# A two-layer trunk with gathered experts: the first list made head by head, and the first row sums placed inside the second tile's projections

## The chip, the cores and the metric

The kernel runs on one core of a Trainium2 chip. The metric is the device time of one execution in microseconds; lower is better. The five engines are TensorE (PE in the profile, with its weight loads as PEld), VectorE (DVE), ScalarE (ACT), GpSimd (POOL) and SyncE (SP). POOL and SP issue the transfers, and 16 DMA engines carry them.

## The reference, cut to what matters

Two layers over 256 tokens of width 1024. Each layer is a token mixer (gated linear attention in the first, differential attention in the second) and then a channel mixer that looks up experts by product keys:

```
qry    = (x_blk @ w_query).reshape(T, 8, 2, 128)
scores = einsum('thpd,hpnd->thpn', qry, sub_keys)
top_s, top_i = top_k(scores, 16)                    # per head and per half of the key
cand_s = top_s[:, :, 0, :, None] + top_s[:, :, 1, None, :]
best_s, best_pos = top_k(cand_s.reshape(T, 8, 256), 16)
idx    = take_along_axis(cand_i, best_pos)          # 16 experts per head and token
gate   = softmax(best_s)
act    = gelu(einsum('thkd,td->thk', expert_u[idx], x_blk))
out    = einsum('thk,thkd->td', gate * act, expert_v[idx])
```

All is float32. A token has 8 heads x 16 picks = 128 experts in each layer, and of each expert a row of 1024 numbers of `expert_u` and one of `expert_v` are read.

## The kernel before, in words

The tokens are two tiles of 128, so with two layers there are four passes of 128 picks each: 512 "pairs". Pair n is one indirect transfer on POOL's queue (L326) that gathers, for each of the 128 tokens of the tile, the u row and the v row of that token's pick: 128 x 2048 float32, 1.05 MB. VectorE then takes the dot product of the u rows with the tokens (`dot`, L1370), ScalarE makes gelu(dot) x gate and a diagonal matrix of it (`expert_weights`: L874, L879, L888), and TensorE multiplies that diagonal with the v rows into two PSUM banks (`expert_sum`, L528: two matmuls of 128x512). The end of `expert_sum(n)` frees the buffer of pair n (semaphore `v_used`), and POOL waits for it before it gathers into that buffer again.

All engines follow one clock of "ticks" that is only an order of work, written out by hand: tick t stands for pair t. `at(t)` on an engine's program emits what falls due before tick t: on DVE the dot of pair t - 4, on ACT the weights of a group of pairs, on PE the sums whose entry of `SUM_T` is below t. Nothing else times them; each engine runs its program in order and waits on semaphores.

Nine buffers hold the pairs of the first two passes: `EARLY` = spare, raw0, raw1, arena 6144, arena 4096, and four in `work`, in turn. The `work` buffers hold the weights of the first layer's output projection until that has run for both tiles (`rows("out", 0)` to `rows("out", 3)`, L408): the gather into work0 waits for the third piece of it (`out_done` 3), that into work2 for the fourth. `LATE` is the order of buffers in the second layer.

A list is 32 picks (two heads) of 128 tokens. `search(tile, b)` on DVE makes it out of the scores, in some forty steps that each wait for the one before: top 16 of each half, sums of the two (256 candidates per head), top 16 of these, and the row numbers; its last instruction (L1474) raises `listed`, and POOL waits for `listed` at every 32nd pair. The first list is made before the first layer's mixer has been finished for the second tile. On PE its query is `first_query`, which runs inside the fourth v projection (`rows("v", 3, ...)`); its scores are `scores(0, 0)`.

Between the first list and tick 16 PE's program is: the rest of the v and r projections, the second tile's attention output `gla_out(1)` (L457, L461, waits for the state that DVE's `gla_state(2)`, L1161, makes), `query(0, 1)` (L501), `o_transposes(1)` (L477), `scores(0, 1)` (L516), `rows("out", 2)`, `rows("out", 3)`, and then `query(0, 2)` with the first sums in it. SyncE loads weights; its four loads of the query weights (2 MB each) fall into the same stretch.

Of the kernel before, what the change touches and what calls it, by code (L numbers as in the profile page):

```python
# [18 lines left out]
P = 128  # L19
D = 1024  # L20
# [41 lines left out]
SEARCH = [0, 6, 28, 50, 66, 84, 100, 112] + [t + SEARCH_T + PAIR_T * b for t in BASE for b in range(LISTS)]  # L62
# [48 lines left out]
EARLY = ("spare", "raw0", "raw1", 6144, 4096, "work0", "work1", "work2", "work3")  # L111
# [15 lines left out]
HOME, TURNS, BEFORE = homes()  # L127


def trunk_kernel(nc, x, positions, norm_mix, norm_ffn, norm_final,  # L130
# [7 lines left out]
    with ctx:  # L138
# [141 lines left out]
        def _(pool):  # L280
# [31 lines left out]
            for n in range(ROWS):  # L312
                if n % LIST == 0:
                    pool.wait_ge(S("listed"), n // LIST + 1)
                if n == EARLY.index(4096):
# [7 lines left out]
                if BEFORE[n] >= 0:  # L323
                    pool.wait_ge(S("v_used"), BEFORE[n] + 1)
# [8 lines left out]
        def _(pe):  # L333
# [58 lines left out]
            def rows(kind, n, beside={}):  # L392
# [12 lines left out]
                for k in range(KD):  # L405
                    if kind == "out":
# [61 lines left out]
            def o_transposes(m):  # L468

                if m:  # L470
                    pe.wait_ge(S("states_ready"), 3)
                else:
                    pe.wait_ge(S("aT_ready"), NT)
                for k in range(KD):
                    if k % 4 == 0:
                        pe.wait_ge(S("o_ready"), 2 * m + k // 4 + 1)
                    last = nc.tensor.transpose(bank_all[:, k * P:(k + 1) * P], ar(A_R + m * D + k * P, P), ident[:])  # L477
# [13 lines left out]
            def query(m, b, beside=None):  # L491
# [16 lines left out]
            def scores(m, b):  # L508
# [3 lines left out]
                if n == 0:  # L512
                    pe.wait_ge(S("keys_loaded"), 16)
# [6 lines left out]
            def expert_sum(n):  # L520
# [4 lines left out]
                pe.wait_ge(S("diag_ready"), n + 1)  # L525
                wait_landed(pe, n)
                for half in range(2):
                    last = nc.tensor.matmul(bank(2 * (tile % NT) + half),  # L528
                                            diags[:, n % DIAGS * P:(n % DIAGS + 1) * P],
# [6 lines left out]
            def at(t):  # L536

                nonlocal summed
                while summed < ROWS and SUM_T[summed] < int(t):
                    expert_sum(summed)  # L540
# [140 lines left out]
            def first_query():  # L681
                hn2_transposes(0)
                query(0, 0)
# [15 lines left out]
            rows("v", 3, {0: lambda: gla_kv(1), 3: first_query, 4: lambda: scores(0, 0)})  # L699
# [5 lines left out]
            rows("out", 2)  # L705
            rows("out", 3)
# [17 lines left out]
        def _(act):  # L724
# [54 lines left out]
            def query_out(n):  # L779
                if n:  # L780
                    act.wait_ge(S("scores_done"), n)
                unit_out("query", n, ar(A_QRY, 512))

            def scores_out(n):
                if n == 0:
                    act.wait_ge(S("states_ready"), 2)
                if n >= 4:
                    act.wait_ge(S("listed"), n - 3)
                unit_out("scores", n, scores_of(n % 4))

# [43 lines left out]
            def o_turned(m, ks):  # L834

                for k in ks:
                    act.wait_ge(S("o_transposed"), 2 * m + k // 4 + 1)
                    A(hnT[:, m, k, :], bank_all[:, k * P:(k + 1) * P], ACT.Copy,
# [30 lines left out]
            def expert_weights(g):  # L869
# [11 lines left out]
                for n in range(first, first + size):  # L881
                    o = n % PICKS
                    if n == 0:
                        act.wait_ge(S("gla_o_done"), NT)
                    if n >= DIAGS:
                        act.wait_ge(S("v_used"), n - DIAGS + 1)
                    act.wait_ge(S("weighted"), n + 1)
                    A(diags[:, n % DIAGS * P:(n % DIAGS + 1) * P], ident[:], ACT.Copy, scale=weights[:, o:o + 1]  # L888
# [129 lines left out]
            query_out(0)  # L1018
            scores_out(0)
# [37 lines left out]
        def _(dve):  # L1057
# [315 lines left out]

            ticks = settled = 0

            def at(t):

                nonlocal ticks, settled
                while ticks < int(t):
# [6 lines left out]
                    if ticks == HN2_T:  # L1386
                        hn2_rows(1)
# [206 lines left out]
```

## Time and profile before

| | us |
|---|---|
| median of 3 runs (lowest, highest) | 1594.83 (1593.88, 1595.12) |
| the profiled execution's own time | 1594.89 |
| its span in the profile | 1593.1 |
| busy in the span: PE / PEld | 1368.5 / 678.9 |
| busy: DVE / ACT / POOL | 955.3 / 539.8 / 568.1 |
| mean granted TensorE clock | 0.965 |
| moved by DMA | 619.33 MB |

The span is the stretch from the first to the last instruction that the profiler saw. Busy times are sums over instructions; a matmul's end is modelled, so PE's busy time overlaps a little with itself. In float32 a matmul appears as two entries in the counts of the profile.

### The profile page before, as it was taken

Reading aid. Unit: us, or ns where it says so; the run is one execution under the profiler, and the core shown is the slowest. Engines: PE = TensorE matmul, PEld = TensorE weight load, DVE = VectorE, ACT = ScalarE, POOL = GpSimd, SP = SyncE. Lnnn points to the kernel's source line nnn. Section 1 sums busy time; section 2 is a strip of 40 time slices with the busy share of each in tenths; the row PEclk is TensorE's granted clock in tenths of the full one; section 3 lists DMA queues with packets and bytes.
Section 4 is the critical chain, followed back from the end, with each engine's and each line's share of the span. In section 5 each row is a group of like instructions: output and inputs, shape, how many; then the busy total and the mean of one; then the engine's idle time right before and its main releaser. Section 6 shows DMA issues by size and latency. Waiting matters only on the chain.

```text
span 1593.1 us, 14572 instructions
## 1 busy us (share of the span) xinstructions
PE 1368.5 (86%) x4153; PEld 678.9 (43%) x4153; DVE 955.3 (60%) x2393; ACT 539.8 (34%) x1655; POOL 568.1 (36%) x532
## 2 busy tenths in 40 slices
PE   7899999899876999879998699788899887777776
PEld 6546555445432443334465344343355432332232
DVE  2325767887784434663567766575447787544544
ACT  2321432323223223661423413465232323332322
POOL 1001354443353433443343333244354343333330
PEclk9999999999998999899999899899999999999999
DMA  8316899999999999999999999999999999999995
GB/s 355 140 53 236 323 420 421 421 421 421 421 421 416 422 422 421 419 399 410 421 420 421 415 420 421 412 415 385 423 420 421 421 420 422 422 421 421 422 421 224
DMA packets 84869, 619.33 MB, mean 389 GB/s; under 512 B 10228, under 2 KB 10264, under 8 KB 11192
## 3 DMA queue, kind: packets, MB, share of 16 engines
q0 software_dynamic: 74768, 551.65, 83.7%
q1 hardware_dynamic: 9648, 66.72, 10.3%
q8 instruction: 34, 0.56, 0.1%
q14 instruction: 43, 0.35, 0.1%
q10 hardware_dynamic: 376, 0.05, 0.0%
HBM read 617.34 MB, written 1.05 MB: 388 GB/s over the span
## 4 chain that ended last, share of the span: by engine, by line
PE 44%; DMA 38%; ACT 7%; DVE 7%; issue 3%; POOL 0%; SPq 0%; ACTq 0%; POOLq 0%; DVEq 0%
PE banks L528 27%; DMA arena<-in_peer_uv_dram,hnT 26%; PE banks L552 6%; DMA spare<-in_peer_uv_dram,hnT 5%; PE banks L408 5%; PE banks L673 2%; DVE arena L1370 2%; DMA raw<-in_peer_uv_dram,hnT 2%; DMA rt<-in_diff_lambda_k_dram 2%; DMA work<-in_peer_uv_dram,hnT 2%; PE banks L501 2%; ACT g_e L888 2%; ACT hnT L879 1%; DVE spare L1370 1%; ACT hnT L874 1%
## 5 line engine op out<-in xcount | busy, mean ns | idle before, releaser
L528 PE MATMUL banks<-arena,g_e 128*128 128x512 f32 x1192 | 581.4, 621 | 131.7 <-ACT g_e L888 130.7
L326 POOL DMA_INDIRECT arena<-in_peer_uv_dram,hnT x298 | 323.6, 1086 | 505.1 <-PE banks L528 498.4
L528 PEld LDWEIGHTS banks<-arena,g_e 128*128 128x128 f32 x1192 | 220.1, 196 | 407.4 <-issue 213.7
L1370 DVE CUSTOM_DVE_ANT_0 arena<-arena,hrows 128x1024 f32<-128x1024 f32 x208 | 252.6, 1222 | 151.8 <-DMA arena<-in_peer_uv_dram,hnT 151.8
L874 ACT ACTIVATE hnT<-hnT 128x2 f32<-128x2 f32 (+1 forms) x240 | 48.7, 203 | 694.5 <-DVE hnT L1370 694.4
L528 PE MATMUL banks<-raw,g_e 128*128 128x512 f32 x420 | 203.2, 616 | 33.2 <-ACT g_e L888 29.1
L888 ACT ACTIVATE g_e<-ident,hnT 128x128 f32<-128x128 f32 x512 | 175.6, 393 | 0.0
L326 POOL DMA_INDIRECT raw<-in_peer_uv_dram,hnT x105 | 115.6, 1101 | 161.7 <-PE banks L528 158.9
L1370 DVE CUSTOM_DVE_ANT_0 arena<-arena,banks 128x1024 f32<-128x1024 f32 x90 | 109.6, 1219 | 83.6 <-DMA arena<-in_peer_uv_dram,hnT 83.6
L326 POOL DMA_INDIRECT spare<-in_peer_uv_dram,hnT x53 | 62.0, 1171 | 213.9 <-DVE hnT L1474 133.0
L528 PEld LDWEIGHTS banks<-raw,g_e 128*128 128x128 f32 x420 | 77.6, 196 | 126.8 <-issue 84.7
L879 ACT ACTIVATE hnT<-hnT,arena 128x1 f32<-128x1 f32 x512 | 121.4, 286 | 27.6 <-DVE arena L1486 4.5
L1370 DVE CUSTOM_DVE_ANT_0 raw<-raw,hrows 128x1024 f32<-128x1024 f32 x79 | 96.2, 1222 | 53.3 <-DMA raw<-in_peer_uv_dram,hnT 53.1
L528 PE MATMUL banks<-work,g_e 128*128 128x512 f32 x224 | 110.8, 624 | 19.8 <-ACT g_e L888 19.6
L552 PE MATMUL banks<-arena,work 128*128 128x512 f32 x256 | 125.2, 597 | 0.0
L528 PE MATMUL banks<-spare,g_e 128*128 128x512 f32 x212 | 101.0, 599 | 5.5 <-ACT g_e L888 5.5
L326 POOL DMA_INDIRECT work<-in_peer_uv_dram,hnT x56 | 60.5, 1081 | 107.0 <-PE banks L528 82.6
L1370 DVE CUSTOM_DVE_ANT_0 work<-work,hrows 128x1024 f32<-128x1024 f32 x56 | 68.6, 1225 | 44.3 <-DMA work<-in_peer_uv_dram,hnT 44.1
L501 PEld LDWEIGHTS banks<-arena 128*128 128x128 f32 x512 | 70.4, 191 | 39.9 <-issue 39.9
L673 PEld LDWEIGHTS banks<-work,arena 128*128 128x128 f32 x512 | 70.0, 192 | 37.7 <-issue 37.7
L552 PEld LDWEIGHTS banks<-arena,work 128*128 128x128 f32 x256 | 49.2, 192 | 63.0 <-issue 61.6
L501 PE MATMUL banks<-arena 128*128 128x128 f32 x512 | 71.2, 275 | 0.8 <-issue 0.8
(214 smaller groups left out, 1242.0 us busy)
## 6 DMA issues: line engine op xcount, KB each, us to landing
arena<-in_diff_in_dram SPq DMA_DIRECT2D x24, 1024.0 KB, 9.3
arena<-in_peer_query_dram SPq DMA_DIRECT2D x16, 1024.0 KB, 9.8
arena<-in_gla_in_dram POOLq DMA_DIRECT2D x5, 2048.0 KB, 23.4
arena<-in_peer_query_dram SPq DMA_DIRECT2D x4, 2048.0 KB, 8.0
arena<-in_diff_out_dram SPq DMA_DIRECT2D x8, 1024.0 KB, 9.2
arena<-in_peer_uv_dram,hnT POOLq DMA_INDIRECT x298, 16.6
work<-in_gla_out_dram POOLq DMA_DIRECT2D x2, 2048.0 KB, 41.4
arena<-in_gla_in_dram SPq DMA_DIRECT2D x2, 1024.0 KB, 8.4
```

The lines of the kernel that those rows point to most:

```text
L326: pool.indirect_dma_start(pair(n), None, table, bass.IndirectOffsetOnAxis(ap=places[:, o:o + 1].bitcast(u32), axis=0)).then_inc(S(f"pair_l ...
L408: last = nc.tensor.matmul(dst, hnT[:, m, k, :], w[:, k * 512:(k + 1) * 512], start=(k == 0), stop=(k == KD - 1))
L501: last = nc.tensor.matmul(dst[:, g * P:(g + 1) * P], ar(A_WQ + b * WBLK + k * 512 + g * P, P), ar(A_HN + m * D + k * P, P), start=(k == 0) ...
L528: last = nc.tensor.matmul(bank(2 * (tile % NT) + half), diags[:, n % DIAGS * P:(n % DIAGS + 1) * P], v_row(n)[:, half * 512:(half + 1) * 512],
L552: last = nc.tensor.matmul(dst, x1(X_T, k * P, P), ar(A_HALF[halves % 4] + k % (KD // 2) * 512, 512), start=(k == 0), stop=(k == KD - 1))
L673: last = nc.tensor.matmul(bank(4 + b)[:, g * P:(g + 1) * P], ar(w, P), x1(X_T, k * P, P), start=(k == 0), stop=(k == KD - 1))
L874: A(acts[:, o:o + size], dots[:, o:o + size], ACT.Gelu).then_inc(S("gelu_done"), 1)
L879: A(weights[:, o:o + 1], acts[:, o:o + 1], ACT.Copy, scale=ar(A_GG + o, 1)).then_inc(S("weighted"), 1)
L888: A(diags[:, n % DIAGS * P:(n % DIAGS + 1) * P], ident[:], ACT.Copy, scale=weights[:, o:o + 1]).then_inc(S("diag_ready"), 1)
L1370: V.tensor_tensor_reduce(out=u_row(n), in0=u_row(n), in1=normed, scale=1.0, scalar=0.0, op0=ALU.mult, op1=ALU.add, accum_out=dots[:, o:o + ...
```

## The change

It does four things. The first list is split into its two heads: `first_query`, `first_scores` and `first_search` each run once per head, on half the columns, and POOL waits for the first head only (`first_listed`) before pair 0, and for the second (`listed`) at pair 16. The first ten pairs use the five buffers outside `work` twice (`FIRST`), and only then come the four `work` buffers. The first sums are placed inside `query(0, 1)` and the two output projections of the second tile (`SUMS_T`, `OUT2_T`, `paced`), instead of behind them, and the ticks of the later queries and of `search(0, 1)` to `(0, 3)` move to suit. `ADDED` is the list of pairs whose row would be added by DVE; it is empty, so `SUMMED` is all pairs and `summed_to(n)` is n + 1: every sum stays on PE. `o_transposes(1)` writes to banks 2 and 3 instead of 0 and 1, which now hold sums.

```diff
-SEARCH = [0, 6, 28, 50, 66, 84, 100, 112] + ...
-GATE_LAG, SETTLE_FIRST = 4, 8
-ADD_T, HN2_T = (8, 10), 12
-QUERY_T, QUERY_TICKS = {2: 10, 3: 22, 4: 38, 5: 56, 6: 74, 7: 90}, 14
-TURN2_T = 16
+SEARCH = [0, 11, 30, 52, 66, 84, 100, 112] + ...
+GATE_LAG, SETTLE_FIRST = 4, 4
+SUMS_T, OUT2_T = 6, 9
+ADD_T, HN2_T = (14, 18), 20
+QUERY_T, QUERY_TICKS = {2: 17, 3: 25, 4: 40, 5: 57, 6: 74, 7: 90}, 14
+TURN2_T = 23
...
-EARLY = ("spare", "raw0", "raw1", 6144, 4096, "work0", "work1", "work2", "work3")
+FIRST = ("spare", "raw0", "raw1", 6144, 4096)
+EARLY = ("work0", "work1", "work2", "work3", "spare", "raw0", "raw1", 6144, 4096)
...
-        at = EARLY[n % len(EARLY)] if n < SLOTS else LATE[(n - SLOTS) % len(LATE)]
+        if n < 2 * len(FIRST):
+            at = FIRST[n % len(FIRST)]
+        elif n < SLOTS:
+            at = EARLY[(n - 2 * len(FIRST)) % len(EARLY)]
+        else:
+            at = LATE[(n - SLOTS) % len(LATE)]
...
+ADDED = []
+SUMMED = [n for n in range(ROWS) if n not in ADDED]
...
-                if n % LIST == 0:
+                if n == 0:
+                    pool.wait_ge(S("first_listed"), 1)
+                elif n == TOPK:
+                    pool.wait_ge(S("listed"), 1)
+                elif n % LIST == 0:
                     pool.wait_ge(S("listed"), n // LIST + 1)
...
-                if n == EARLY.index("work0"):
+                if n == 2 * len(FIRST) + EARLY.index("work0"):
                     pool.wait_ge(S("out_done"), 3)
-                if n == EARLY.index("work2"):
+                if n == 2 * len(FIRST) + EARLY.index("work2"):
                     pool.wait_ge(S("out_done"), 4)
...
                 for k in range(KD):
+                    if paced is not None:
+                        at(paced + (k + 1) / 2)
                     if kind == "out":
...
+                        if n == 1:
+                            at(SUMS_T + 3 * (KD * g + k + 1) / (4 * KD))
...
+            def first_head():
                 hn2_transposes(0)
-                query(0, 0)
+                unit("query", 0)
+                first_query(0)
+
+            def second_head():
+                unit("scores", 0)
+                first_scores(0)
+                first_query(1)
...
-            rows("v", 3, {0: lambda: gla_kv(1), 3: first_query, 4: lambda: scores(0, 0)})
+            rows("v", 3, {0: lambda: gla_kv(1), 3: first_head, 4: second_head, 5: lambda: first_scores(1)})
...
-            rows("out", 2)
-            rows("out", 3)
+            rows("out", 2, paced=OUT2_T)
+            rows("out", 3, paced=OUT2_T + KD // 2)
...
             r_out(3)
+            at(1)
             o_squares(1)
             o_root(1)
+            at(SUMS_T + 2)
             query_out(1)
+            at(SUMS_T + 3)
             o_turned(1, range(KD))
...
-            search(0, 0)
+            first_search(0)
             gla_state(2)
+            first_search(1)
+            at(SUMS_T)
             o_rows(1)
```

`first_search(j)` is the body of `search` for one head:

```python
two_rounds((2 * j, 2 * j + 1), lambda i: sc[:, i * NK:(i + 1) * NK], A_TS, A_TI)
...
two_rounds((j,), lambda i: cand, A_BS, A_BP)
...
V.tensor_tensor(places[:, c:c + TOPK].bitcast(i32), ar(A_IJ, TOPK), ar(A_IJ + TOPK, TOPK),
                ALU.add).then_inc(S(("first_listed", "listed")[j]), 1)
```

On POOL's queue, from the first gather on, the kernel before has these rows (L326 is the gather; the buffer is the name ahead of the arrow, `arena` for both 6144 and 4096):

```order
L326 DMA spare<-in_peer_uv_dram,hnT 128x2048 [waits listed]
L326 DMA raw<-in_peer_uv_dram,hnT 128x2048 x2
L326 DMA arena<-in_peer_uv_dram,hnT 128x2048
L326 DMA arena<-in_peer_uv_dram,hnT 128x2048 [waits kv_done]
L326 DMA work<-in_peer_uv_dram,hnT 128x2048 [waits out_done]
L326 DMA work<-in_peer_uv_dram,hnT 128x2048
L326 DMA work<-in_peer_uv_dram,hnT 128x2048 [waits out_done]
L326 DMA work<-in_peer_uv_dram,hnT 128x2048
L326 DMA spare<-in_peer_uv_dram,hnT 128x2048 [waits v_used]
```

The changed kernel has these in the same place (L350 is the gather now):

```order
L350 DMA spare<-in_peer_uv_dram,hnT 128x2048 [waits first_listed]
L350 DMA raw<-in_peer_uv_dram,hnT 128x2048 x2
L350 DMA arena<-in_peer_uv_dram,hnT 128x2048
L350 DMA arena<-in_peer_uv_dram,hnT 128x2048 [waits kv_done]
L350 DMA spare<-in_peer_uv_dram,hnT 128x2048 [waits v_used]
L350 DMA raw<-in_peer_uv_dram,hnT 128x2048 [waits v_used] x2
L350 DMA arena<-in_peer_uv_dram,hnT 128x2048 [waits v_used] x2
L350 DMA work<-in_peer_uv_dram,hnT 128x2048 [waits out_done]
L350 DMA work<-in_peer_uv_dram,hnT 128x2048
L350 DMA work<-in_peer_uv_dram,hnT 128x2048 [waits out_done]
L350 DMA work<-in_peer_uv_dram,hnT 128x2048
L350 DMA spare<-in_peer_uv_dram,hnT 128x2048 [waits v_used]
```

Pairs 5 to 9 now wait for the sums of pairs 0 to 4, and the two waits for the output projection stand ahead of pairs 10 and 12 instead of 5 and 7.

On PE, from `query(0, 1)` to the first matmuls of the third output projection, the kernel before has no sum (L501 is the query, L477 the transposes, L516 the scores, L408 the projection):

```order
L501 MATMUL banks<-arena 128x128 [waits query_out,hn2T_ready,wq_loaded1]
L501 MATMUL banks<-arena 128x128 x31
L477 MATMUL banks<-ident,arena 128x128 [waits o_ready,states_ready]
L477 MATMUL banks<-ident,arena 128x128 x3
L477 MATMUL banks<-ident,arena 128x128 [waits o_ready]
L477 MATMUL banks<-ident,arena 128x128 x3
L516 MATMUL banks<-arena 128x128 [waits scores_out,query_out]
L516 MATMUL banks<-arena 128x128 x3
L408 MATMUL banks<-work,hnT 128x512 [waits oT_low,r_out]
```

The changed kernel starts the same stretch so (L528 is the query now and L556 the sum of a pair):

```order
L528 MATMUL banks<-arena 128x128 [waits query_out,hn2T_ready,wq_loaded1]
L528 MATMUL banks<-arena 128x128 x9
L556 MATMUL banks<-spare,g_e 128x512 [waits pair_loaded_spare,diag_ready,states_ready]
L556 MATMUL banks<-spare,g_e 128x512
L528 MATMUL banks<-arena 128x128 x11
L556 MATMUL banks<-raw,g_e 128x512 [waits pair_loaded_raw0,diag_ready]
L556 MATMUL banks<-raw,g_e 128x512
L528 MATMUL banks<-arena 128x128 x10
L556 MATMUL banks<-raw,g_e 128x512 [waits pair_loaded_raw1,diag_ready]
L556 MATMUL banks<-raw,g_e 128x512
L528 MATMUL banks<-arena 128x128
```

The sum of pair 0 stands behind the tenth matmul of the query. Sums 3 to 6 follow inside the third output projection, with the last of its eight matmuls behind sum 6, and sums 7 to 10 inside the fourth, with its last matmul behind sum 10.

On ACT the kernel before has, from the last r projection's eviction (L765) on:

```order
L765 ACTIVATE arena<-banks 128x512 [waits r_done] x2
L825 ACTIVATE arena,stat<-banks 128x256 [waits gla_o_done]
L825 ACTIVATE arena,stat<-banks 128x256 x3
L831 ACT_TABLE_LOAD
L737 ACTIVATE stat<-stat 128x4 [waits mean_ready]
L765 ACTIVATE arena<-banks 128x512 [waits query_done,scores_done]
L838 ACTIVATE hnT<-banks,gains 128x128 [waits o_transposed] x8
L765 ACTIVATE arena<-banks 128x512 [waits scores_done]
```

The changed kernel has there (L822 the eviction, L932 the Exp of the gates and its table, L892 the squares, L794 the root, L942 the gelu):

```order
L822 ACTIVATE arena<-banks 128x512 [waits r_done] x2
L932 ACT_TABLE_LOAD
L932 ACTIVATE arena<-arena 128x32 [waits gate_args]
L933 ACT_TABLE_LOAD
L892 ACTIVATE arena,stat<-banks 128x256 [waits gla_o_done]
L892 ACTIVATE arena,stat<-banks 128x256 x3
L898 ACT_TABLE_LOAD
L794 ACTIVATE stat<-stat 128x4 [waits mean_ready]
L942 ACT_TABLE_LOAD
L942 ACTIVATE hnT<-hnT 128x2 [waits u_dotted]
L947 ACTIVATE hnT<-hnT,arena 128x1 [waits gelu_done,settled]
L958 ACTIVATE g_e<-ident,hnT 128x128 [waits weighted,gla_o_done]
```

The gates' Exp with two table loads now stands ahead of the squares, and the first gelu behind the root with a load of its own; the diagonal of pair 0 (L958) comes after all of it.

## Rows read from the trace of the kernel before

**Rows 1.** The page, part 2: GB/s moved in 40 equal slices

```profile
GB/s 355 140 53 236 323 420 421 421 421 421 421 421 416 422 422 421 419 399 410 421 420 421 415 420 421 412 415 385 423 420 421 421 420 422 422 421 421 422 421 224
```

**Rows 2.** Waits: engine, line, waited for: us in total, times, longest

```profile
DVE arena L1370 <- DMA arena<-in_peer_uv_dram,hnT: 235.4, 192, 3.7
```

**Rows 3.** Windows: busy per engine (entries), granted PE clock, DMA share, GB/s

```profile
147.00:165.00 18.00, 18.00 (x114) 12.76 (x114) 6.21 (x18) 8.13 (x23) 3.04 (x4) 1.00 0.97 403
165.00:178.00 13.00, 13.00 (x32) 5.79 (x31) 9.08 (x40) 4.96 (x17) 3.85 (x4) 1.00 0.44 162
178.00:500.00 322.00, 281.04 (x940) 147.28 (x938) 244.81 (x663) 99.51 (x335) 138.80 (x125) 0.97 1.01 420
500.00:515.00 15.00, 10.12 (x19) 4.01 (x20) 10.30 (x22) 7.34 (x19) 8.13 (x7) 0.89 1.00 404
```

**Rows 4.** Timeline of POOL: start, us, operation, idle before it and releaser

```profile
144.95 0.99 POOL L326 DMA_INDIRECT spare<-in_peer_uv_dram,hnT  x1 [132.96 <-DVE hnT L1474]
...
169.34 1.42 POOL L326 DMA_INDIRECT work<-in_peer_uv_dram,hnT  x1 [18.39 <-PE banks L408]
...
176.20 1.32 POOL L326 DMA_INDIRECT work<-in_peer_uv_dram,hnT  x1 [4.20 <-PE banks L408]
...
503.84 0.94 POOL L326 DMA_INDIRECT spare<-in_peer_uv_dram,hnT  x1 [22.85 <-PE banks L528]
```

**Rows 5.** Source L326, window 140 to 215: issue to landing of its transfers

```profile
DMA to landing us min/median/max: 5.9/10.1/16.0
```

**Rows 6.** Timeline of DVE: first list, o_rows(1), and two dots

```profile
128.78 0.88 DVE L1414 MAX8 arena<-arena 128x8 f32<-128x128 f32 x4 [8.49 <-ACT arena L765]
...
144.49 0.19 DVE L1474 TENSOR_TENSOR hnT<-arena 128x32 int32<-128x32 f32 x1
...
156.86 0.18 DVE L1075 RECIPROCAL stat<-stat 128x4 f32<-128x4 f32 x1 [1.42 <-ACT stat L737]
...
159.27 1.21 DVE L1370 CUSTOM_DVE_ANT_0 spare<-spare,hrows 128x1024 f32<-128x1024 f32 x1
...
175.49 1.23 DVE L1370 CUSTOM_DVE_ANT_0 work<-work,hrows 128x1024 f32<-128x1024 f32 x1 [3.63 <-DMA work<-in_peer_uv_dram,hnT]
```

**Rows 7.** Timeline of PE, first query to the first sums

```profile
118.82 7.38 PE L501 MATMUL banks<-arena 128*128 128x128 f32 x64 [0.83 <-issue]
126.04 1.02 PE L408 MATMUL banks<-arena,hnT 128*128 128x512 f32 x2
...
146.34 0.67 PE L457 MATMUL banks<-arena 128*128 128x256 f32 x2 [1.58 <-issue]
...
152.98 7.31 PE L501 MATMUL banks<-arena 128*128 128x128 f32 x64
160.13 1.04 PE L477 MATMUL banks<-ident,arena 128*128 128x128 f32 x8
...
162.03 13.90 PE L408 MATMUL banks<-work,hnT 128*128 128x512 f32 x32
175.77 1.88 PE L528 MATMUL banks<-spare,g_e 128*128 128x512 f32 x4
177.48 3.60 PE L528 MATMUL banks<-raw,g_e 128*128 128x512 f32 x8
```

**Rows 8.** Timeline of ACT, 153 to 178 us

```profile
153.18 0.60 ACT L765 ACTIVATE arena<-banks 128x512 f32<-128x512 f32 x1 [12.94 <-PE banks L408]
...
155.26 1.28 ACT L831 ACT_TABLE_LOAD   x1
156.55 0.20 ACT L737 ACTIVATE stat<-stat 128x4 f32<-128x4 f32 x1
...
164.85 0.23 ACT L864 ACTIVATE arena<-arena 128x32 f32<-128x32 f32 x1
...
177.44 0.68 ACT L888 ACTIVATE g_e<-ident,hnT 128x128 f32<-128x128 f32 x2
```

**Rows 9.** Timeline of PE, window 484 to 494: two sums after a wait

```profile
490.68 3.78 PE L528 MATMUL banks<-work,g_e 128*128 128x512 f32 x4 [5.62 <-ACT g_e L888]
```

More of the change, by code:

```diff
@@ L127, with summed_to, added_to @@
 HOME, TURNS, BEFORE = homes()
+ADDED = []
+SUMMED = [n for n in range(ROWS) if n not in ADDED]
+def summed_to(n):
+    return sum(k <= n for k in SUMMED)
+def added_to(n):
+    return sum(k <= n for k in ADDED)
 def trunk_kernel(nc, x, positions, norm_mix, norm_ffn, norm_final,
@@ L468, in o_transposes @@
             def o_transposes(m):
[L470 to L472 removed]
+                if m == 0:
                     pe.wait_ge(S("aT_ready"), NT)
@@ L539, in at @@
                 while summed < ROWS and SUM_T[summed] < int(t):
-                    expert_sum(summed)
+                    if summed not in ADDED:
+                        expert_sum(summed)
                     summed += 1
@@ L678, in query1, with first_query, first_scores @@
                 halves += 2
-            def first_query():
-                hn2_transposes(0)
-                query(0, 0)
+            def first_query(half):
+                pe.wait_ge(S("wq_loaded0"), 16)
+                pe.wait_ge(S("hn2T_ready"), 2)
+                dst = bank(unit_bank("query", 0))
+                for g in (2 * half, 2 * half + 1):
+                    for k in range(KD):
+                        last = nc.tensor.matmul(dst[:, g * P:(g + 1) * P], ar(A_WQ + k * 512 + g * P, P),
+                                                ar(A_HN + k * P, P), start=(k == 0), stop=(k == KD - 1))
+                last.then_inc(S(("query0_half_done", "query_done")[half]), 1)
+            def first_scores(half):
+                pe.wait_ge(S(("query0_half_out", "query_out")[half]), 1)
+                if half == 0:
+                    pe.wait_ge(S("keys_loaded"), 16)
+                dst = bank(unit_bank("scores", 0))
+                for g in (2 * half, 2 * half + 1):
+                    last = nc.tensor.matmul(dst[:, g * P:(g + 1) * P], ar(A_QRY + g * P, P),
+                                            ar(A_KEYT + g * P, P), start=True, stop=True)
+                last.then_inc(S(("scores0_half_done", "scores_done")[half]), 1)
+            def first_head():
+                hn2_transposes(0)
+                unit("query", 0)
[4 more added lines that the diff above has]
+                first_query(1)
             hx_transposes()
@@ L1372, in dot, with added @@
                                        ).then_inc(S("u_dotted"), 1)
+            def added(n):
+                if added_to(n) > 1:
+                    dve.wait_ge(S("v_added"), added_to(n) - 1)
+                dve.wait_ge(S("weighted"), n + 1)
+                o = n % PICKS
+                V.scalar_tensor_tensor(out=h[:, 0, :], in0=v_row(n), scalar=weights[:, o:o + 1], in1=h[:, 0, :],
+                                       op0=ALU.mult, op1=ALU.add).then_inc(S("v_added"), 1)
             ticks = settled = 0
@@ L1387, in at @@
                         hn2_rows(1)
+                    for n in ADDED:
+                        if SUM_T[n] == ticks:
+                            added(n)
                     while settled < TILES * LISTS and max(needed_at(settled) + GATE_LAG, SETTLE_FIRST) <= ticks:
@@ L1490, in add_experts @@
                 m = tile % NT
-                dve.wait_ge(S("v_used"), (tile + 1) * SLOTS)
+                dve.wait_ge(S("v_used"), summed_to((tile + 1) * SLOTS - 1))
+                if tile == 0 and ADDED:
+                    dve.wait_ge(S("v_added"), len(ADDED))
                 for half in range(2):
```

104 lines of the change are left out of this document (83 added, 21 removed).

## The prediction, made before the changed kernel was run

> **What bounds the kernel now.** I read the page's slices first. From the sixth slice to the last but one the transfers run at 412 to 423 GB/s in nearly every slice, the lowest being 385 and 399; only the first five slices, the first 200 us, are far below [rows 1]. So the whole expert part is bound by its transfers, and a pair costs its transfer: 128 x 2048 x 4 bytes = 1.049 MB at 421 GB/s = 2.49 us. The waits agree: the dots wait for landings, 192 times and 235 us for the arena buffers alone [rows 2]. PE being busy for 86% of the span says little, since it waits for transfers too.
>
> What remains to be won or lost is the time at which that stream becomes unbroken, and how many pairs have been fetched by then. The windows give it: between 147 and 165 us the engines are full with the first five pairs and a query block, between 165 and 178 they are used for 0.44 of the time, and from 178 on they stay at 1.01 to 500 us [rows 3]. The timeline of POOL says why. Pairs 0 to 4 are issued from 144.95, when the list is done; pair 5 (work0) waits 18.39 us for the third output projection and goes at 169.34, and pair 7 (work2) waits for the fourth and goes at 176.20 [rows 4]. After that POOL no longer starves the transfers. So the end of the kernel hangs on one event: **pair 7 is issued at 176.20 with seven pairs behind it**, and 505 pairs follow at the rate of the engines. If the unbroken stream starts at another time and with another number of pairs behind it, the end moves by the difference of times less 2.49 us per extra pair.
>
> **The first list by heads.** The first half of the query ends after half of 126.04 - 118.82 = 7.22 us, so the matmul behind it starts at 122.43, not 126.04 [rows 7]. The search started 2.74 us after that point [rows 6, 7]; with two score matmuls and half-size evictions I take 2.35, so DVE starts at 124.8. A whole list took 144.49 + 0.19 - 128.78 = 15.9 us [rows 6]. One head has as many dependent steps on half the columns: between 7.95 (all of it scales) and 15.9 (none does), and I take 9, since most rows of it are large ones. The first head is done at 133.8 and pair 0 goes at about 134.1, 10.9 us earlier. Two heads cost some 18 us for 15.9; the second ends near 147, under waits.
>
> What does the lead bring? Only pairs 0 to 4 can use it, since pair 5 now waits for the sum of pair 0. It moves five transfers into a stretch that was half empty, and by itself brings nothing that outlasts pair 5. There is one gain for PE: `gla_state(2)` now stands between the heads, so `gla_out(1)` finds its state ready and loses its wait of 1.58 us [rows 7]. All that follows on PE and ACT starts 1.58 earlier.
>
> **The first sum.** PE starts `query(0, 1)` at 152.98 - 1.58 = 151.40 and runs ten matmuls of (160.13 - 152.98) / 32 = 0.223 us [rows 7], so it stands at sum 0 at 153.6. Sum 0 needs its diagonal from ACT. ACT evicts the last r piece at 153.18 - 1.58 = 151.60. Eviction and squares take 155.26 - 153.18 = 2.08 [rows 8]. The change puts the gates' Exp in here with two table loads, 2 x 1.29 + 0.25 = 2.83 [rows 8]: that makes 156.51. The root's load and the root take 1.29 + 0.20 [rows 8]: 158.00. Gelu needs a load again, 1.29: 159.29. From the end of a dot (175.49 + 1.23) to the start of the diagonals is 0.72, and the first diagonal is half of 0.68 [rows 6, 8]: 160.35. Dots 0 and 1 are no obstacle, as DVE is free from 147. So **PE waits 6.7 us**, where before it had no wait in this stretch. Queued behind sum 0 on PE are the rest of the query, both output projections and ten more sums, and on POOL pair 5 and all after it.
>
> After such a wait PE starts slowly: two matmuls of a sum that came after 5.62 us of waiting took 3.78 us against 1.88 [rows 7, 9], and the granted clock fell below 1 around there (0.89 over 500 to 515 us [rows 3]). I add 1.9 once.
>
> **To the end of the fourth projection.** PE then has 22 query matmuls, 4.9; transposes and scores, 162.03 - 160.13 = 1.9; sixteen projection matmuls, 175.77 - 162.03 = 13.7; and eleven sums (0 to 10) of 177.48 - 175.77 = 1.71, together 18.8 [rows 7]. That is 39.4, and from 160.35 with the 1.9 it ends at 201.6. The third projection ends before the last eight matmuls and four sums, 13.7 earlier: 187.9 (169.3 before). I checked sum 10 against its data: pairs 10 and 11 are issued from 188.3, the first is dotted 175.49 - 169.34 = 6.15 later [rows 4, 6] and the second 2.49 behind it at 197.0; dot, gelu, weights and diagonal (1.23 + 0.72 + 0.34) give 199.3, while PE comes to sum 10 at 199.0. So 0.3 more: 201.9. The pairs before have more room: pair 7, which sum 6 waits for, is weighted some 5 us before PE asks.
>
> POOL issued pair 7 0.43 us after the fourth projection's end [rows 4, 7]; now it issues pair 12 at 202.3. The buffers of pairs 14 to 19 are free by then, so eight pairs, 20 us of transfers, go out in one burst and the stream is unbroken from there.
>
> **The sum.** The event is 202.3 - 176.20 = 26.1 us later, with twelve pairs behind it and not seven: 5 x 2.49 = 12.45. That is +13.7. Put in another way: between pair 4 and pair 12 seven transfers (17 us) are spread over more than 40 us, at the pace at which PE works through sum and projection, 1.71 + 2 x 0.86 = 3.4 us a pair against the 2.49 of a transfer.
>
> **What is given back.** At the end of the first layer the order of buffers changes phase: the first LATE pair in spare (133) waited for sum 126 and left POOL idle for 22.85 us [rows 4]; the transfers fell to 404 GB/s for 15 us after that [rows 3], which is 15 x 17/421 = 0.6 us lost. Now its predecessor is pair 122, so the 0.6 comes back. The moved ticks of later queries and searches cost nothing: the transfers hide them, and each list is still due before its 32nd pair. Were that cover gone, a late list would stop POOL for the missing part of its 15.9 us. Everything after tick 24 is in the same order, so a stream that is 13 us late stays so.
>
> **Total:** 1594.89 (the profiled execution; the median is 1594.83, no different) + 13.7 - 0.6 = 1608.0.
>
> **Where a rule and a row differ.** Four table loads stand ahead of the first diagonal. The root started 1.29 us after its load [rows 8], with nothing between. The Trainium skill, in "ScalarE: Activation LUTs", section "What ACT_TABLE_LOAD costs", puts a drain of about 1.38 us on top of each switch, 2.66 in all. By that rule the four switches would hold PE 4 x 1.38 = 5.5 us longer, an estimate from that page, and the result would be near 1613.5. The rows show the load alone, and my sum goes by them.
>
> **Rivals.**
> (a) *The wait at sum 0 is absent or short*, because ACT is through earlier or the clock does not fall. Then PE runs 153.6 + 39.4 = 193.0 without a stop, pair 12 goes at 193.5, 17.3 - 12.45 = +4.8, less 0.6: 1599.1. Against it: the ACT rows add up in program order and none can be skipped. This is also the floor of my mechanism.
> (b) *More waits*: the landings in this stretch take the median of 10.1 us from issue and not 5.9 [rows 5], so that sum 10 waits 4 us longer: 1612. For it: bursts of pairs share the engines. Against: here the engines are half empty.
> (c) *The lead carries through*, the other side: the unbroken stream starts with the first list, and all 512 pairs come 10.9 us earlier: 1594.9 - 10.9 - 0.6 = 1583.4. It decides if pair 12 is issued before 176.20 + 12.45 = 188.65, so the projection and eleven sums must end at 188.2. With PE's 39.4 us of work after 153.6 that is 4.8 us too early even without one wait; it would take sums overlapped with projections at much less than 1.71 us.
> (d) *No change*: the hole before is merely traded for an equal one, pair 12 issued between 186 and 192. It needs both no wait and cheaper sums.
>
> **How the numbers follow.** The main line (PE waits 5 to 8 us, 1604 to 1611) has 0.60; (a) and what lies between it and the main line 0.17; (b) and beyond 0.09, of which the drain has 0.02; (c) 0.08; (d) 0.06. About 0.2%, 3 us, is what can be told from no change here. Slower is then 0.60 + 0.17 + 0.09 = 0.86, same 0.06, faster 0.08. The range runs from the bottom of (a), 1598, to just above (b), 1613.
>
> **What would show it.** In the trace after: pair 0 issued near 134; PE idle some 6.7 us before the first sum, released by ACT's diagonal, with four table loads before that; the fourth projection's end near 202 and eight gathers in a burst behind it; DMA share well under 0.6 between 160 and 202 and 1.01 after; dots of the same pair about 13 us later than before from pair 20 on. I would be wrong if the gathers of pairs 5 to 9 went out at 2.5 us intervals, or if the transfers later in the kernel, which are not at 421 everywhere, closed their own gaps and took the delay up.

## The result and the profile after

| | before | after |
|---|---|---|
| median of 4 runs (lowest, highest), us | 1594.36 (1593.33, 1595.12) | 1608.39 (1607.13, 1608.51) |
| span of the profiled execution, us | 1593.1 | 1606.7 |
| busy PE / DVE / ACT, us | 1368.5 / 955.3 / 539.8 | 1371.7 / 958.5 / 542.0 |
| moved by DMA, MB | 619.33 | 619.33 |

The ratio after to before is 1.0087, 95% interval [1.0069, 1.0104]: slower by 14.0 us, where 13.1 were forecast. The two profiled executions are 13.6 us apart (spans 1606.7 and 1593.1).

The work is the same and so are the bytes. The page's slices show where the time is; this row answers to [rows 1]:

```profile
GB/s 354 136 53 287 184 377 421 421 421 421 421 420 422 419 421 422 418 400 402 421 421 421 422 418 421 422 418 380 417 421 421 421 421 421 421 422 421 421 421 226
```

The fourth slice moved more than before (287 against 236 GB/s), which is the earlier first head; the fifth and sixth moved less (184 and 377 against 323 and 420). From the seventh on the two rows are alike. The same in windows that answer to [rows 3] (from and to, length, busy time and entries of PE, PEld, DVE, ACT, POOL, granted clock, DMA share, GB/s):

```profile
147.00:165.00 18.00, 11.16 (x49) 6.70 (x48) 8.84 (x22) 10.29 (x25) 0.95 (x1) 0.81 0.73 308
165.00:178.00 13.00, 13.00 (x70) 8.96 (x69) 3.34 (x8) 4.31 (x15) 2.59 (x3) 1.00 0.71 243
178.00:205.00 27.00, 26.71 (x73) 12.50 (x72) 11.42 (x41) 3.83 (x15) 4.92 (x6) 1.00 0.47 161
205.00:515.00 310.00, 265.46 (x885) 140.19 (x884) 236.54 (x649) 96.88 (x321) 133.39 (x123) 0.96 1.01 420
500.00:515.00 15.00, 6.78 (x9) 2.86 (x10) 3.70 (x6) 2.57 (x10) 2.16 (x3) 0.69 1.02 423
```

The engines were full from 178 us on before; now they are at 0.47 between 178 and 205 and full from there. PE is busy in that window (26.71 of 27 us), so it sets the pace.

One window over the whole stretch gives the loss in bytes, first before and then after:

```profile
130.00:205.00 75.00, 73.42 (x300) 41.99 (x299) 54.54 (x176) 26.41 (x72) 22.57 (x20) 1.00 0.83 329
130.00:205.00 75.00, 67.87 (x238) 36.00 (x237) 37.88 (x126) 20.91 (x58) 13.23 (x14) 0.95 0.68 254
```

By 205 us the changed kernel has moved 75 GB/s x 75 us = 5.6 MB less, and at 421 GB/s that is 13.4 us.

The timeline of POOL says which gather waited for what (start, us, operation, idle before it and its releaser), and answers to [rows 4]:

```profile
134.23 0.99 POOL L350 DMA_INDIRECT spare<-in_peer_uv_dram,hnT  x1 [121.97 <-DVE hnT L1614]
...
164.05 0.95 POOL L350 DMA_INDIRECT spare<-in_peer_uv_dram,hnT  x1 [23.82 <-PE banks L556]
168.63 0.94 POOL L350 DMA_INDIRECT raw<-in_peer_uv_dram,hnT  x1 [3.63 <-PE banks L556]
...
180.72 0.94 POOL L350 DMA_INDIRECT arena<-in_peer_uv_dram,hnT  x1 [2.50 <-PE banks L556]
188.45 0.94 POOL L350 DMA_INDIRECT work<-in_peer_uv_dram,hnT  x1 [6.79 <-PE banks L434]
...
202.74 0.94 POOL L350 DMA_INDIRECT work<-in_peer_uv_dram,hnT  x1 [12.11 <-PE banks L434]
```

Pair 0 goes 10.7 us earlier than before. Then POOL waits 23.82 us for the sum of pair 0, gets pairs 5 to 9 out at some 4 us each, and pair 12 at 202.74. The eight pairs behind it, the last at 213.44, go out in a row with no wait but the issue's own 0.3 us.

PE in the same stretch, which answers to [rows 7]; L483 is the attention output, L528 the query, L556 the sum of a pair, L434 the projection:

```profile
144.23 0.59 PE L483 MATMUL banks<-arena 128*128 128x256 f32 x2
...
150.79 2.39 PE L528 MATMUL banks<-arena 128*128 128x128 f32 x20
160.03 3.75 PE L556 MATMUL banks<-spare,g_e 128*128 128x512 f32 x4 [6.84 <-issue]
163.57 3.07 PE L528 MATMUL banks<-arena 128*128 128x128 f32 x22
166.48 1.88 PE L556 MATMUL banks<-raw,g_e 128*128 128x512 f32 x4
...
199.62 1.98 PE L556 MATMUL banks<-work,g_e 128*128 128x512 f32 x4 [0.29 <-ACT g_e L958]
201.44 1.02 PE L434 MATMUL banks<-work,hnT 128*128 128x512 f32 x2
202.30 1.72 PE L528 MATMUL banks<-arena 128*128 128x128 f32 x14
```

The attention output (L483) no longer has a wait ahead of it. PE stands 6.84 us before sum 0; the profile puts it down to "issue", but the ACT timeline, which answers to [rows 8], shows what was late:

```profile
150.99 0.60 ACT L822 ACTIVATE arena<-banks 128x512 f32<-128x512 f32 x1 [11.12 <-PE banks L434]
151.61 1.28 ACT L932 ACT_TABLE_LOAD   x1
152.90 0.23 ACT L932 ACTIVATE arena<-arena 128x32 f32<-128x32 f32 x1
153.15 1.28 ACT L933 ACT_TABLE_LOAD   x1
154.44 0.39 ACT L892 ACTIVATE arena<-banks 128x256 f32<-128x256 f32 x1
...
156.03 1.28 ACT L898 ACT_TABLE_LOAD   x1
157.32 0.21 ACT L794 ACTIVATE stat<-stat 128x4 f32<-128x4 f32 x1
157.55 1.28 ACT L942 ACT_TABLE_LOAD   x1
158.84 0.20 ACT L942 ACTIVATE hnT<-hnT 128x2 f32<-128x2 f32 x1
...
159.53 0.69 ACT L958 ACTIVATE g_e<-ident,hnT 128x128 f32<-128x128 f32 x2
```

ACT works with next to no gap from 150.99 to the first diagonal, with four table loads in it, and sum 0 starts 0.5 us after that diagonal's start. Behind the wait PE is slow. This window shows the granted clock (the last number but two) behind the wait in the changed kernel:

```profile
160.00:162.00 2.00, 1.97 (x3) 0.97 (x4) 2.00 (x4) 0.22 (x1) 0.00 (x0) 0.50 0.10 41
```

0.50 is the lower of the clock's two levels, 1.2 of 2.4 GHz. It is 0.50 to 163.5, 0.66 from there to 165, and 1.00 behind that.

### The profile page after: what moved, and what is told of

The parts are those of the page before. It is cut to its first block, busy times and chain, and to the rows that moved or that the text cites. A ratio compares the mean times of both kernels' runs of the same rounds, so it can differ in the third digit from the quotient of the medians.

```text
span 1606.7 us, 14590 instructions
## 1 busy us (share of the span) xinstructions
PE 1371.7 (85%) x4153; PEld 679.9 (42%) x4153; DVE 958.5 (60%) x2407; ACT 542.0 (34%) x1658; POOL 552.5 (34%) x532
## 2 busy tenths in 40 slices
DMA packets 84869, 619.33 MB, mean 385 GB/s; under 512 B 10228, under 2 KB 10264, under 8 KB 11192
## 4 chain that ended last, share of the span: by engine, by line
PE 41%; DMA 40%; ACT 7%; DVE 6%; issue 4%; POOL 0%; SPq 0%; ACTq 0%; POOLq 0%; DVEq 0%
DMA arena<-in_peer_uv_dram,hnT 32%; PE banks L556 25%; PE banks L581 5%; PE banks L434 4%; DMA raw<-in_peer_uv_dram,hnT 4%; DVE arena L1445 3%; PE banks L702 2%; DMA rt<-in_diff_lambda_k_dram 2%; DMA work<-in_peer_uv_dram,hnT 2%; ACT g_e L958 2%; ACT hnT L947 1%; PE banks L528 1%; ACT hnT L942 1%; ACT L794 0%; ACT L995 0%
## 5 line engine op out<-in xcount | busy, mean ns | idle before, releaser
L556 PE MATMUL banks<-arena,g_e 128*128 128x512 f32 x1200 | 582.9, 619 | 127.6 <-ACT g_e L958 126.5
L350 POOL DMA_INDIRECT arena<-in_peer_uv_dram,hnT x300 | 322.5, 1075 | 529.1 <-PE banks L556 522.0
L556 PEld LDWEIGHTS banks<-arena,g_e 128*128 128x128 f32 x1200 | 220.8, 196 | 403.5 <-issue 214.5
L942 ACT ACTIVATE hnT<-hnT 128x2 f32<-128x2 f32 (+1 forms) x240 | 48.8, 203 | 709.4 <-DVE hnT L1445 709.0
L556 PE MATMUL banks<-raw,g_e 128*128 128x512 f32 x424 | 208.1, 622 | 35.5 <-ACT g_e L958 31.5
L958 ACT ACTIVATE g_e<-ident,hnT 128x128 f32<-128x128 f32 x512 | 175.7, 393 | 0.6 <-ACT hnT L947 0.6
L350 POOL DMA_INDIRECT raw<-in_peer_uv_dram,hnT x106 | 112.0, 1056 | 179.6 <-PE banks L556 171.2
L556 PEld LDWEIGHTS banks<-raw,g_e 128*128 128x128 f32 x424 | 78.3, 197 | 128.9 <-issue 78.2
L350 POOL DMA_INDIRECT spare<-in_peer_uv_dram,hnT x53 | 56.5, 1067 | 219.5 <-DVE hnT L1614 122.0
L556 PE MATMUL banks<-work,g_e 128*128 128x512 f32 x212 | 104.6, 624 | 19.6 <-ACT g_e L958 19.3
L556 PE MATMUL banks<-spare,g_e 128*128 128x512 f32 x212 | 104.0, 614 | 16.5 <-ACT g_e L958 9.7
L1445 DVE CUSTOM_DVE_ANT_0 work<-work,hrows 128x1024 f32<-128x1024 f32 x53 | 64.8, 1223 | 36.4 <-DMA work<-in_peer_uv_dram,hnT 36.4
L350 POOL DMA_INDIRECT work<-in_peer_uv_dram,hnT x53 | 54.9, 1037 | 88.6 <-PE banks L556 67.6
L528 PEld LDWEIGHTS banks<-arena 128*128 128x128 f32 x448 | 65.3, 196 | 41.3 <-issue 41.3
L974 ACT ACTIVATE work<-banks 128x512 f32<-128x512 f32 (+3 forms) x44 | 23.4, 532 | 141.4 <-PE banks L581 60.5
```

The costliest lines, as they stand in the source:

```text
L350: pool.indirect_dma_start(pair(n), None, table, bass.IndirectOffsetOnAxis(ap=places[:, o:o + 1].bitcast(u32), axis=0)).then_inc(S(f"pair_l ...
L528: last = nc.tensor.matmul(dst[:, g * P:(g + 1) * P], ar(A_WQ + b * WBLK + k * 512 + g * P, P), ar(A_HN + m * D + k * P, P), start=(k == 0) ...
L556: last = nc.tensor.matmul(bank(2 * (tile % NT) + half), diags[:, slot * P:(slot + 1) * P], v_row(n)[:, half * 512:(half + 1) * 512], start ...
L942: A(acts[:, o:o + size], dots[:, o:o + size], ACT.Gelu).then_inc(S("gelu_done"), 1)
L958: A(diags[:, turn % DIAGS * P:(turn % DIAGS + 1) * P], ident[:], ACT.Copy, scale=weights[:, o:o + 1]).then_inc(S("diag_ready"), 1)
L974: A(dst, src, ACT.Copy, scale=scale).then_inc(S(done), 1)
```

## The experiments

Eight kernels were run, four at a time, each four with the kernel before among them (its median 1594.47 and 1594.06). The changed kernel was not run again beside them, so a difference to its 1608.39 is less sure than one to the kernel before.

**The list by heads alone.** The kernel before, with `first_query`, `first_scores` and `first_search` as in the change; the buffers, the ticks and the places of the sums are those of before. The edit is shown against the changed kernel, as in all that follow, and cut:

```diff
-QUERY_T, QUERY_TICKS = {2: 17, 3: 25, 4: 40, 5: 57, 6: 74, 7: 90}, 14
+QUERY_T, QUERY_TICKS = {2: 10, 3: 22, 4: 38, 5: 56, 6: 74, 7: 90}, 14
...
-EARLY = ("work0", "work1", "work2", "work3", "spare", "raw0", "raw1", 6144, 4096)
+EARLY = ("spare", "raw0", "raw1", 6144, 4096, "work0", "work1", "work2", "work3")
...
-            rows("out", 2, paced=OUT2_T)
+            rows("out", 2, paced=None)
```

> The kernel before with only the first list split by heads; buffers, ticks and the order on PE are those of before. If the end hangs on pair 7's issue (my account), the lead of pair 0 (some 11 us) is lost at pair 5, and only the 1.6 us that PE gains at the second tile's attention output remain: 1593.2 us, pair 7 issued at 174.6. If the lead carries through (rival c), about 1583.5.

Measured: 1592.38 us (1590.25 to 1593.24), ratio to before 0.9985 [0.9976, 0.9995]: 2.1 us faster. The rows of POOL:

```profile
135.29 0.99 POOL L348 DMA_INDIRECT spare<-in_peer_uv_dram,hnT  x1 [123.28 <-DVE hnT L1607]
...
175.08 1.17 POOL L348 DMA_INDIRECT work<-in_peer_uv_dram,hnT  x1 [4.21 <-PE banks L432]
```

Pair 0 is issued 9.7 us earlier than before and pair 7 only 1.1. The lead does not carry through.

Two traces can't be laid on each other to the tenth of a us. The first 90 us, in which all these kernels have the same work, do not take the same time in every execution. The first tile's output projections, which stand ahead of the first list, start here in the kernel before, the changed one and this one:

```profile
97.67 13.90 PE L408 MATMUL banks<-work,hnT 128*128 128x512 f32 x32
97.35 13.90 PE L434 MATMUL banks<-work,hnT 128*128 128x512 f32 x32
98.42 13.90 PE L432 MATMUL banks<-work,hnT 128*128 128x512 f32 x32
```

Over all ten traces that start lies between 96.36 and 98.66. Counted from it, pair 0 of this kernel goes 10.4 us earlier than before and pair 7 goes 1.9 earlier, which fits the 2.1 that was measured.

**The whole list, with all the rest of the change.**

```diff
-                if n == 0:
-                    pool.wait_ge(S("first_listed"), 1)
-                elif n == TOPK:
-                    pool.wait_ge(S("listed"), 1)
-                elif n % LIST == 0:
+                if n % LIST == 0:
...
-            first_search(0)
-            gla_state(2)
-            first_search(1)
+            search(0, 0)
+            gla_state(2)
```

> The changed kernel with the first list made whole again; the sums stay inside the projections and the buffers in their new order. My account: the slowdown is all in the second part, so about 1608.4 + 1.6 = 1610, with pair 0 at 145 and pair 5 near 165.6. If the split into heads were part of the loss, this would be clearly under 1608.

Measured: 1611.54 us (1610.40 to 1613.93), ratio 1.0112 [1.0093, 1.0131]. The split is worth about 3 us in the changed kernel, and no part of the loss. My figure of 1.6 was short: sum 0 is 2.0 us later (162.00 against 160.03), and the slow clock holds longer behind it, 3.70 against 3.07 us for the next eleven query matmuls (the granted clock is still 0.50 from 165.5 to 167.0):

```profile
162.00 3.75 PE L554 MATMUL banks<-spare,g_e 128*128 128x512 f32 x4 [6.84 <-issue]
165.55 3.70 PE L524 MATMUL banks<-arena 128*128 128x128 f32 x22
```

**The order of buffers without the mixing.** The changed kernel with the sums, ticks and ACT's order of before:

```diff
-QUERY_T, QUERY_TICKS = {2: 17, 3: 25, 4: 40, 5: 57, 6: 74, 7: 90}, 14
+QUERY_T, QUERY_TICKS = {2: 10, 3: 22, 4: 38, 5: 56, 6: 74, 7: 90}, 14
...
-                        if n == 1:
-                            at(SUMS_T + 3 * (KD * g + k + 1) / (4 * KD))
...
-            rows("out", 2, paced=OUT2_T)
-            rows("out", 3, paced=OUT2_T + KD // 2)
+            rows("out", 2, paced=None)
+            rows("out", 3, paced=None)
```

It differs from the kernel with the heads alone in the order of buffers and nothing else (the two waits for the output projection move with it).

> The changed kernel with its split list and its new order of buffers, but with the sums and ticks where they were before, behind both projections. It tells the two halves of the change apart. My account: pair 5 waits for sum 0 at about 174.6 and goes near 175.5, pairs 6 to 8 follow at 1.72 us and the work buffers at once, so the stream is unbroken from near 178 with five pairs behind it where it was seven: 2 x 2.49 later, 1599. If the new order of buffers alone were the loss, it would be near 1608; if the mixing alone, near 1593.

Measured: 1599.26 us (1598.23 to 1599.98), ratio 1.0031 [1.0018, 1.0044]. Pair 5 waits 35.51 us and is issued at 175.77, with the engines at 0.07 of their time between 165 and 178, and full soon after:

```profile
175.77 0.94 POOL L350 DMA_INDIRECT spare<-in_peer_uv_dram,hnT  x1 [35.51 <-PE banks L554]
```

```profile
165.00:178.00 13.00, 13.00 (x32) 5.79 (x31) 4.64 (x20) 2.24 (x9) 1.45 (x2) 1.00 0.07 11
178.00:200.00 22.00, 17.20 (x82) 11.44 (x81) 16.15 (x47) 7.74 (x20) 9.45 (x10) 0.92 0.98 378
```

So the order of buffers costs 6.9 us (1599.26 against 1592.38 for the heads alone, the single difference). The mixing, with the ticks and ACT's order that come with it, costs 9.1 more, though it was to fill just this hole. It fills it with five pairs, and pushes the end of the projections, on which everything else waits, from 173.6 to 202.3.

**The weights ahead of the squares.** On ACT, the Exp goes into an idle stretch and the first group ahead of `o_squares(1)`:

```diff
             r_out(2)
+            at(1)
+            act.preload_act_table(ACT.Silu)
             r_out(3)
-            at(1)
+            at(6)
             o_squares(1)
```

> The changed kernel with the gates' Exp on ScalarE put between the last two r evictions and the first group's weights ahead of the squares. My account: TensorE's wait at sum 0 falls from 6.8 to about 1 us, the slow clock behind it goes, a wait of 1.4 us appears at sum 2, so the end comes 7 us earlier: 1601.5. If the wait at sum 0 did not matter (another bound, such as the landings, sets the fourth projection's end), no change: 1608.

Measured: 1600.83 us (1599.71 to 1602.67), ratio 1.0042 [1.0028, 1.0057]. That is 7.6 us less than the changed kernel. PE's waits stand at sums 0 and 2, where they were expected (0.81 at sum 2, where 1.4 were expected, and 0.69 at sum 10), and sum 0 takes next to its normal time:

```profile
154.26 1.96 PE L556 MATMUL banks<-spare,g_e 128*128 128x512 f32 x4 [0.90 <-issue]
156.06 2.62 PE L528 MATMUL banks<-arena 128*128 128x128 f32 x22
...
163.43 1.98 PE L556 MATMUL banks<-raw,g_e 128*128 128x512 f32 x4 [0.81 <-ACT g_e L958]
```

With 2.4 us of waits left it is still slower than before, by 6.4 us. This is close to the floor that rival (a) gave.

With this run the loss can be taken apart. The heads give 2.1 us, the order of buffers costs 6.9, the sums inside the query and the projections cost 1.6 more (1600.83 against 1599.26), and the wait that ACT's order puts ahead of sum 0, with the slow clock behind it, costs 7.6. Together that is 13.9. So the mixing itself is nearly an even trade once the five pairs use the small buffers first; half of the loss is the new place of the Exp and the first weights on ACT. The 1.6 is a difference between kernels of different groups of runs and could be 1 us off.

**A warm wait.** The first quarter of `query(0, 1)` is computed four times over, so that PE works through most of its wait:

```diff
+                    for k in list(range(KD)) * (3 if n == 1 and g == 0 else 0):
+                        nc.tensor.matmul(dst[:, 0:P], ar(A_WQ + b * WBLK + k * 512, P),
+                                         ar(A_HN + m * D + k * P, P), start=(k == 0), stop=(k == KD - 1))
```

> The changed kernel with the first quarter of the second query computed four times over on TensorE (24 more matmuls of 0.22 us, into the same place), so that TensorE waits some 1.5 us at sum 0 and not 6.8. My account: only the slow clock behind the wait goes, sum 0 takes 1.9 and not 3.75 us and the query matmuls behind it 0.45 us less, so 2.3 us earlier: 1606. If the clock's fall had another cause than the wait, sum 0 stays at 3.75 us and the time at 1608 or above.

Measured: 1605.70 us (1604.93 to 1606.68), ratio 1.0074 [1.0057, 1.0091]; 2.7 us below the changed kernel's 1608.39, or 2.4 if each is taken against the kernel before that ran beside it (11.6 and 14.0 above it). The size is less sure than the rows:

```profile
155.16 2.40 PE L531 MATMUL banks<-arena 128*128 128x128 f32 x20
159.04 1.96 PE L559 MATMUL banks<-spare,g_e 128*128 128x512 f32 x4 [1.48 <-issue]
160.83 2.62 PE L531 MATMUL banks<-arena 128*128 128x128 f32 x22
```

Sum 0 takes 1.96 us instead of 3.75, and the matmuls behind it 2.62 instead of 3.07. The granted clock is 1.00 from 159 to 165. The wait's cost in clock is 1.8 + 0.45 us.

**The first rows added on VectorE.** Pairs 0 to 10 go into `ADDED`, and the sum that starts the banks is the first one left:

```diff
-ADDED = []
+ADDED = list(range(11))
...
-                                            start=(n % SLOTS == 0), stop=(n % SLOTS == SLOTS - 1))
+                                            start=(n == FIRST_OF[tile]), stop=(n % SLOTS == SLOTS - 1))
```

> The changed kernel with the rows of pairs 0 to 10 added on VectorE (the list ADDED holds them), so no sum stands inside the query and the two projections on TensorE; only where a sum starts its banks is changed beside it. My account: the fourth projection ends near 172 and pairs 5 to 9 are released by VectorE at some 2.4 us a pair from 161.5 on, so about twelve pairs are out by 176 where the kernel before had seven: near 1584. If the loss came from the two waits for the output projection standing later in POOL's queue and not from TensorE's sums, it would stay near 1600 or above.

Measured: 1589.84 us (1587.81 to 1590.98), ratio 0.9966 [0.9955, 0.9976]. Faster than before, so the two waits for the output projection, later in POOL's queue, are no loss in themselves; it is 6 us short of what I expected. The rows say why:

```profile
164.83 2.08 PE L542 MATMUL banks<-arena 128*128 128x128 f32 x8 [4.11 <-ACT arena L823]
166.69 15.89 PE L435 MATMUL banks<-work,hnT 128*128 128x512 f32 x32
182.42 1.72 PE L529 MATMUL banks<-arena 128*128 128x128 f32 x14
```

PE waits 4.11 us for ACT to evict the query, because the weights of pairs 2 and 3, whose dots end at 163.4, stand ahead of that eviction in ACT's program. The wait slows the clock again (granted 0.50 from 164.8 to 169, and 15.89 us of projections where they took 13.90 before), and the fourth projection ends at 182.4, not at 172. I had moved the sums off PE and overlooked that ACT's order still had them in it.

**Both remedies together.** As the last one, with ACT's order mended and rows 0 and 1 added ahead of `o_rows(1)`; and a second kernel with only pairs 0 to 4 on VectorE and the other sums behind the projections:

```diff
             r_out(2)
+            at(1)
+            act.preload_act_table(ACT.Silu)
             r_out(3)
-            at(1)
+            at(SUMS_T)
             o_squares(1)
             o_root(1)
-            at(SUMS_T + 2)
             query_out(1)
-            at(SUMS_T + 3)
...
-                        if SUM_T[n] == ticks:
+                        if (SUM_T[n] if n > 1 else SUMS_T - 1) == ticks:
                             added(n)
```

> The kernel of the run added, with the gates' Exp and the weights of pairs 0 and 1 ahead of the squares on ScalarE, the later weights behind the evictions that TensorE waits for, and rows 0 and 1 added ahead of the second tile's output rows on VectorE. My account: pairs 5 and 6 go at about 156, the fourth projection ends near 174.5, the hole in the transfers shrinks to a few us: 1582 to 1586. Rival: VectorE becomes the bound of the stretch, with a dot and an addition of 2.4 us a pair beside the second list, and it stays near 1590.

> As added_early, but only pairs 0 to 4 are added on VectorE, and the sums from pair 5 on stand on TensorE behind both output projections. My account: as many pairs are out at the end of the projections, and VectorE has six additions less: 1582 to 1585. If VectorE's load does not matter, the same as added_early.

Measured: 1584.92 us (1581.95 to 1586.50), ratio 0.9937 [0.9920, 0.9954], and 1585.31 us (1584.59 to 1586.09), ratio 0.9942 [0.9926, 0.9959]. Both beat the kernel before by 9 us and the changed one by 23. The rows of POOL in the first:

```profile
155.04 1.86 POOL L351 DMA_INDIRECT spare<-in_peer_uv_dram,hnT  x1 [14.88 <-DVE h L1456]
...
165.35 1.68 POOL L351 DMA_INDIRECT raw<-in_peer_uv_dram,hnT  x1 [7.22 <-DVE h L1456]
...
174.78 0.94 POOL L351 DMA_INDIRECT work<-in_peer_uv_dram,hnT  x1 [0.93 <-PE banks L435]
```

Pair 12 goes at 174.78, where the kernel before sent pair 7 at 176.20. By the account of the prediction that is -1.4 - 12.45 = -13.9 us; measured is -9. Here the account fails, and the windows of this kernel say where:

```profile
165.00:178.00 13.00, 11.07 (x37) 5.62 (x35) 11.73 (x29) 1.37 (x6) 9.16 (x8) 1.00 0.78 282
178.00:200.00 22.00, 10.58 (x44) 6.68 (x45) 21.96 (x56) 5.47 (x15) 10.87 (x8) 0.69 1.01 424
130.00:205.00 75.00, 60.57 (x258) 35.65 (x257) 64.73 (x177) 26.86 (x64) 28.52 (x23) 0.91 0.95 383
```

The engines are full from 178 on, so nothing starves them later. But the account counts pairs that are issued, and pairs 7 to 11 are issued within 7.2 us just ahead of pair 12 and land 6.4 to 10.6 us after their issue, so several of them are still on their way. In bytes the sum comes out: by 205 us this kernel has moved (383 - 329) x 75 = 4.1 MB more than the kernel before, which is 9.6 us. What is left of the hole, 0.78 between 165 and 178, stands behind pair 7: POOL waits 7.22 us for the addition of pair 2 on VectorE. The additions of pairs 5 to 10 made no difference, as five additions and eleven give the same time. The 1585.31 is just above the 1582 to 1585 that was expected.

## Why the prediction was right, and where it was off, point by point

- **What bounds the kernel.** Right, and the basis of all else: the end hangs on when the unbroken stream starts and on how many pairs are behind it. By the change's own event, pair 12 at 202.74 against pair 7 at 176.20, the shift is 26.54 - 12.45 = 14.1 us; the bytes moved by 205 us say 13.4, the medians 14.0 and the two profiled executions 13.6. The windows from 205 us on show the same 420 GB/s as before from 178 on, so nothing closed later.
- **The list by heads.** Forecast 133.8 for the end of the first head and 134.1 for pair 0; the trace has 134.0 and 134.23. That this is so close is luck: the search of the head starts at 124.17 where I had 124.8, and takes 9.8 us where I had 9. The lead brought nothing past pair 5. What I put at 1.58 us, PE's lost wait, is 1.9 us from the first tile's output projections to the second query, 2.1 us on the kernel before and about 3 in the changed kernel.
- **The first sum.** Forecast 6.7 us of waiting, found 6.84, with ACT's chain as worked out: Exp and its two loads, squares, root, a load for Gelu. Each of the loads took 1.28 and the next instruction began 1.29 after it. No drain is to be seen behind any of the four. By the rule of the Trainium skill ("ScalarE: Activation LUTs", "What ACT_TABLE_LOAD costs") there would be 1.38 us more each, and by the estimate from it 1613.5 in all; the trace does not agree, and the measurement decides.
- **The clock.** Mis-sized a little: I took 1.9 for sum 0 alone, and it was 1.87 there and 0.45 in the query matmuls behind it. This is the 0.4 us by which pair 12 was later than forecast; sum 0 started 0.3 us earlier than forecast and PE's own work took 0.3 longer, which cancel.
- **To the end of the fourth projection.** From sum 0 to its end are 202.30 - 160.03 = 42.3 us. Less the 2.3 of the clock and the 0.3 at sum 10, that is 39.7 of PE's work, and 39.4 were forecast. The wait at sum 10 was 0.29, forecast 0.3.
- **What is given back.** The step was right in its place: the transfers run at 423 GB/s from 500 to 515 us where they ran at 404, since POOL no longer waits 22.85 us there. Whether the 0.6 us reached the end can't be told. The two profiled executions say so (14.1 - 0.6 = 13.5 against the 13.6 between their spans), the medians do not (14.0), and the runs of one kernel differ by 1.4 to 1.8 us.
- **The rivals.** (a) did not come up, as the wait was there, and is real when made: 1600.8 with the waits nearly gone, against 1599.1 worked out. (b) did not come up, though landings of the first pairs took up to 23.6 us beside the query weights; none of these was on the path, and pairs 10 and 11, which sum 10 waits for, landed in 5.6 and 7.5. (c) is refuted by the heads alone, -2.1 and not -10.9. (d) is out as well: pair 12 went at 202.74, not between 186 and 192.
- **What the account can't do.** It takes pairs issued for pairs moved. That was good enough here, where no earlier pair was still on its way when pair 12 went; with both remedies together it gives -13.9 us, and -9 were measured.

## What to carry to other kernels

In a kernel that is bound by a stream of transfers, put a number on each edit by one event: when does the stream become unbroken, and how much has been moved by then, in bytes and not in transfers issued. An earlier first transfer is worth nothing if the buffers behind it are freed at the old time. Work placed inside a stage to free buffers sooner delays that stage's own end, and what waits for the end (here four large buffers behind one in-order queue) has to be set against it; here the two nearly cancelled (1.6 us), and the larger losses were the new order of buffers (6.9) and one wait that came from another engine's order (7.6). The freeing was cheaper on an engine with slack, and then the order of every other engine had to be gone through again.

## What was not expected of the hardware

The slow clock after a wait of 6.84 us lasted different times behind the same instruction: eleven matmuls took 3.07 us in one kernel and 3.70 in another that had the same wait. After a wait of 0.90 or 1.48 us there was no slowing (1.96 us for sum 0, granted clock 1.00), while 4.11 us of waiting before the scores brought 2.0 us more in the projections behind (15.89 against 13.90). The gathers of pairs 0 to 4, issued together with the query weights' loads, took 8.1 to 23.6 us to land, and the shortest of the changed kernel in this stretch took 5.5.
